# A streaming encoder layer: x of the first tile in float32, x of the second tile projected in the first mixer, and weights converted in another order

## The chip, the cores and the metric

The kernel runs on the 8 cores of one Trainium2 chip. Each core handles one stream: 4096 new frames of a prompt and 64 frames of a running (sample) stream. The metric is the device time of the slowest core, in microseconds.

## What is computed

One layer on 1024-wide frames. One combined projection feeds two mixers, their outputs go through one output projection, and a gated MLP follows:

```
z, xbc, dt_raw, q, k, v = split(x @ w_in)
xbc = silu(causal_conv4(xbc)) ;  xs, B, C = split(xbc)
y = SSD(xs, dt, A, B, C, state) + D * xs         # 8 heads x 64, state 128, blocks of 64
y = gated_rms_norm(y, z)
o = band_attention(q, k, v)                      # window 128 + own chunk, ALiBi, sinks
h = LN1(2**0.25 * x + [y ; o] @ w_out)
out = LN2(2**0.25 * h + (silu(h @ w_gate) * (h @ w_up)) @ w_down)      # D_FF = 2816
```

Outputs are the rows of both streams and the new states and caches. Inputs and weights are float32 in DRAM; matmuls run in bf16.

## The kernel before, in words

**Tiles.** The prompt is cut into tiles t = 1 to 8 of 512 rows (four blocks of 128). Tile 0 is the sample stream's 64 rows and travels with tile 1. `ORDER` (from line 310) is one list of items (stage, tile, index). Each engine's program walks this one list, so every engine does its part of the items in this order. For tile t the order is: projections of t with leftovers of t-1 in between; gate/up of t-1 (`gu`, 11 items) with the convolutions of t; then the mixer of t with the down projection of t-1 (`dn`) in between. For t = 1 there is no earlier tile, so its mixer has only itself.

**Stages.** `xt` transposes x into `xT` (bf16, TensorE L666, copied out by ScalarE L933 and VectorE L1145). `z`, `q`, `x` (L687, L700), `k`, `v`, `kvo`, `dt` are the projections; `x` fills `Upre` (copies L979, L1193), and `cv`/`cs` are the convolution and its SiLU (L1000, three taps L1201 on VectorE, L1007). The mixer of a block has `sc`, `pv` (attention), `fa`, `L`, `seg`, `MT`, `ya`, `st` (SSD), `bb`, `gn` (norm), `mt` (transposes of both outputs), `oa` (output projection L849), `os`, `ob` (LayerNorm 1: L1136, GpSimd L506 to L510, L1084), `ht` (float32 transposes of h, L858). In tile 1 every `ya`, `st` and `mt` has filler ahead of it: `warm(pt, n)` (L647) issues 3, 4 or 5 matmuls whose result is never used. `xT` and `Upre` are reused in the mixer as scratch (`PT`, `xdte`, `xsD`; `decay`, `MT`), so the next tile's x can't be there until the mixer is over.

**Weights.** They come in 43 pieces of 128 x 2048: z 0 and 1, q 2 and 3, k/v 4, x 5 to 8, gate/up 9 to 30, down 31 to 42. They pass through a ring of 6 slots (512 KB each in bf16), in the order of `LOADS`. A load waits until the piece 6 loads earlier is used. Only GpSimd's queue can cast from float32. The nine projection pieces of tile 1 are cast from `wp` into slots (`load_cast`, L524) and stored to `wscr` in DRAM by SP (L468). Gate/up and down pieces are cast from DRAM to DRAM (`convert`, L502): ten after the rows of tile 2, then six slot loads on GpSimd's queue (L532), then twelve more, and the down pieces one per `gu` item of tile 1. All other loads go from `wscr` on SP's queue (L464).

**x.** Tile 1 is read twice: as bf16 rows into `hT` (`xb`, L537) on GpSimd's queue for the transposes, and as float32 rows into `hb` on SP's queue (L475) for the residual, after the nine stores. The sample rows come as bf16 (L544) and float32 (L479).

**PSUM.** Projections rotate over banks 0 to 3 (`dense`), mixer stages over pairs (2,3), (4,5), (6,7) (`two`).

The lines that the change and the prediction's steps touch are those, and `piece_here`, `used`, `first_projections` and the loop that builds `ORDER`.

## Time and profile before

| | us |
|---|---|
| median of 3 runs | 1707.55 (1706.39 to 1708.84) |
| profiled execution, span of its slowest core (5) | 1703.7 |
| spans of the 8 cores | 1697.9 to 1703.7 |
| TensorE busy | 1574.3 (92%) |
| VectorE busy | 975.6 (57%) |
| ScalarE busy | 600.9 (35%) |
| GpSimd busy | 491.8 (29%) |

Every query below is of core 5 and counts microseconds from the start of its span. A row of waits names who waited, for whom, how long in all, how often and the longest. A timeline row has a start, a duration, the engine and line, and in brackets the idle time before it. A DMA row has the size of one and the time from issue to landing.

### The profile page before, as it was taken

How to read it: one execution, taken by the hardware profiler on the slowest of the kernel's cores; microseconds unless marked ns; L12 is line 12 of the kernel's file. 1: busy time of each engine (PE TensorE's matmuls, PEld its weight loads, DVE VectorE, ACT ScalarE, POOL GpSimd, SP SyncE). 2: the span in 40 equal slices, each digit the busy share in tenths (PEclk: the TensorE clock that was granted, in tenths of full speed). 3: DMA queues.
4: the chain of work that ended last, by engine and by line, in shares of the span. 5: the costliest groups of instructions: out<-in, count | busy, mean ns of one | idle time of the engine just before them, and what ended most of it. 6: DMA issues, size and time to landing. Idle time of an engine off the chain costs nothing.

```text
span 1703.7 us, 32205 instructions; the slowest of 8 cores (1697.9 to 1703.7 us)
## 1 busy us (share of the span) xinstructions
PE 1574.3 (92%) x11118; PEld 956.5 (56%) x11118; DVE 975.6 (57%) x1503; ACT 600.9 (35%) x974; POOL 491.8 (29%) x517
## 2 busy tenths in 40 slices
PE   3778779999999999999999999999999999997996
PEld 2444535577546764576546754576446764575455
DVE  2638237384575847485566747485656737486114
ACT  2455313342433342343433443343333443343210
POOL 1222023010740147001820146011810155012803
PEclk9889989999999999999999999999999999998998
DMA  9899979922546235623555255613553245512533
GB/s 185 188 157 179 123 173 198 208 69 100 181 157 180 72 137 186 203 83 115 183 169 144 72 172 175 192 69 125 186 195 106 80 163 177 169 69 81 198 118 118
DMA packets 68376, 249.43 MB, mean 146 GB/s; under 512 B 8310, under 2 KB 8566, under 8 KB 67484
## 3 DMA queue, kind: packets, MB, share of 16 engines
q1 hardware_dynamic: 54368, 193.71, 35.4%
q0 software_dynamic: 13552, 53.11, 17.2%
q8 instruction: 96, 1.57, 0.4%
q14 instruction: 60, 0.49, 0.1%
q10 hardware_dynamic: 300, 0.55, 0.1%
HBM read 257.49 MB, written 39.87 MB: 175 GB/s over the span
## 4 chain that ended last, share of the span: by engine, by line
PE 81%; DVE 6%; DMA 5%; issue 4%; ACT 2%; POOL 1%; DVEq 0%; ACTq 0%; SPq 0%; POOLq 0%
PE bank L879 35%; PE bank L911 16%; PE bank L700 8%; PE bank L849 6%; PE bank L687 3%; DMA sb_slot<-wscr 3%; PE bank L858 2%; DMA sb_hT<-x 1%; PE bank L773 1%; PE bank L758 1%; PE bank L762 1%; DVE sb_F L1201 1%; PE bank L793 1%; PE bank L719 1%; PE bank L666 1%
## 5 line engine op out<-in xcount | busy, mean ns | idle before, releaser
L879 PE MATMUL bank<-sb_hT,sb_slot 128*128 128x512 bf16 x2816 | 610.7, 379 | 3.0 <-DVE sb_hT L1346 1.4
L879 PEld LDWEIGHTS bank<-sb_hT,sb_slot 128*128 128x128 bf16 x2816 | 274.6, 98 | 333.1 <-issue 4.1
L911 PE MATMUL bank<-sb_slot,sb_act 128*128 128x256 bf16 x2816 | 332.6, 274 | 5.7 <-DVE sb_act L1366 3.2
L911 PEld LDWEIGHTS bank<-sb_slot,sb_act 128*128 128x128 bf16 x2816 | 273.2, 99 | 52.4 <-issue 13.0
L1366 DVE TENSOR_TENSOR sb_act<-sb_sgf,bank 128x512 bf16<-128x512 f32 x176 | 118.3, 684 | 260.7 <-PE bank L879 248.8
L1201 DVE SCALAR_TENSOR_TENSOR sb_F<-sb_pre,sb_cf,sb_F 128x512 f32<-128x512 bf16 x192 | 243.4, 1269 | 19.5 <-ACT sb_F L1000 6.1
L1101 ACT ACTIVATE sb_sgf<-bank 128x512 f32<-128x512 f32 x176 | 105.1, 597 | 405.7 <-PE bank L879 365.1
L700 PE MATMUL bank<-sb_xT,sb_slot 128*128 128x512 bf16 x768 | 178.5, 390 | 27.5 <-DMA sb_slot<-wscr 16.4
L514 POOL TENSOR_TENSOR sb_hb<-sb_hb,sb_cf 128x1024 f32<-128x1024 f32 x61 | 152.1, 2493 | 25.6 <-ACT sb_hb L1112 24.9
L516 POOL TENSOR_TENSOR sb_hb<-sb_hb,sb_cf 128x1024 f32<-128x1024 f32 x61 | 151.9, 2490 | 9.0 <-POOL sb_hb L514 0.4
L700 PEld LDWEIGHTS bank<-sb_xT,sb_slot 128*128 128x128 bf16 x768 | 76.2, 100 | 118.9 <-issue 38.0
L849 PE MATMUL bank<-sb_wout,sb_mix 128*128 128x512 bf16 x528 | 119.3, 379 | 0.7 <-DVE sb_sgf L1281 0.5
L584 POOL TENSOR_SCALAR sb_rms<-sb_rss 128x2 f32<-128x2 f32 x33 | 6.3, 191 | 386.0 <-ACT sb_gn L1073 386.0
L506 POOL TENSOR_SCALAR sb_l_ve<-sb_l_mv 128x1 f32<-128x1 f32 x66 | 15.9, 241 | 346.5 <-DVE sb_l_mv L1138 345.3
L1337 DVE SCALAR_TENSOR_TENSOR sb_hb<-sb_hb,bank 128x1024 f32<-128x1024 f32 x32 | 39.1, 1221 | 94.9 <-PE bank L849 94.9
L1381 DVE SCALAR_TENSOR_TENSOR sb_hb<-sb_hb,bank 128x256 f32<-128x256 f32 x128 | 52.8, 416 | 60.2 <-PE bank L911 59.6
L537 POOL DMA_DIRECT2D sb_hT<-x x32 | 17.4, 554 | 236.0 <-PE bank L879 236.0
L849 PEld LDWEIGHTS bank<-sb_wout,sb_mix 128*128 128x128 bf16 x528 | 51.5, 98 | 57.3 <-issue 2.1
L1136 DVE BATCH_NORM_STATS2 sb_l_st<-sb_hb 128x6 f32<-128x512 f32 x128 | 81.7, 680 | 1.5 <-issue 1.1
L1193 DVE CAST sb_pre<-bank 128x512 bf16<-128x512 f32 x32 | 22.1, 692 | 99.9 <-PE bank L700 99.9
L1031 ACT ACTIVATE sb_xT<-bank 128x1024 bf16<-128x1024 f32 x64 | 65.7, 1026 | 11.1 <-PE bank L762 11.0
L1079 ACT COPY sb_mix<-bank 128x1024 bf16<-128x1024 bf16 x33 | 33.3, 1010 | 101.9 <-PE bank L840 101.9
(215 smaller groups left out, 1828.9 us busy)
## 6 DMA issues: line engine op xcount, KB each, us to landing
sb_slot<-wscr SPq DMA_DIRECT2D x297, 512.0 KB, 4.2
sb_hb<-x SPq DMA_DIRECT2D x32, 512.0 KB, 9.7
y<-sb_hb POOLq DMA_DIRECT2D x32, 512.0 KB, 4.0
wscr<-wp POOLq DMA_DIRECT2D x30, 512.0 KB, 67.5
sb_slot<-wscr SPq DMA_DIRECT2D x32, 384.0 KB, 5.0
sb_hT<-x POOLq DMA_DIRECT2D x32, 256.0 KB, 8.5
sb_slot<-wp POOLq DMA_DIRECT2D x9, 512.0 KB, 23.0
wscr<-sb_slot SPq DMA_DIRECT2D x9, 512.0 KB, 9.9
```

Source lines behind the costliest of these rows:

```text
L514: e.tensor_tensor(out=dst[:], in0=dst[:], in1=cfc(gcol, 1024), op=ALU.mult).then_inc(mine, 1)
L516: e.tensor_tensor(out=dst[:], in0=dst[:], in1=cfc(bcol, 1024), op=ALU.add).then_inc(mine, 1)
L700: m = e.matmul(pt[:, 0:T], sl[:, kc, cols(cc)], xT[:, kc, :] if t else xT_s[:, kc, :], start=kc == 0, stop=kc == 7)
L849: m = e.matmul(bank(k + dh), mix[par][:, kc, :], wout[:, kc, dh * 512:(dh + 1) * 512], start=kc == 0, stop=kc == 7)
L879: m = e.matmul(pt, sl[:, kc, cols(jj)], hT[:, kc, :], start=kc == 0, stop=kc == 7)
L911: m = e.matmul(pt[:, 0:256], act_b[:, f, cols(b)], w_, start=f == 0, stop=f == 21)
L1031: e.activation(out=PT[g].rearrange("p a b -> p (a b)"), in_=pair(k), func=AF.Exp, scale=0.125).then_inc(EV[("sc", t, i)][0], 1)
L1101: e.activation(out=sg[jj], in_=bank(BK[("gu", t, j, 0)]), func=AF.Silu).then_inc(EV[("gu", t, j, 0)][0], 1)
L1136: e.bn_stats(out=s["st"][:, hh * 6:(hh + 1) * 6], in_=src[:, hh * 512:(hh + 1) * 512]).then_inc(mine, 1)
L1201: e.scalar_tensor_tensor(out=acc[a][:, 0:T], in0=pre_of(t)[:, i, k:k + T], scalar=cf[:, CW + i * 4 + k:CW + i * 4 + k + 1], in1=acc[a][:, ...
L1366: e.tensor_tensor(out=act_b[:, j, :], in0=sg[jj], in1=bank(BK[("gu", t, j, 1)]), op=ALU.mult).then_inc(EV[("gu", t, j, 1)][0], 1)
L1381: e.scalar_tensor_tensor(out=h, in0=h, scalar=ALPHA, in1=bank(BK[("dn", t, u)])[0:p1, 0:256], op0=ALU.mult, op1=ALU.add).then_inc(EV[("dn" ...
```

## The change

- Tile 1 and the sample rows are transposed from float32: their only load is now the one into `hb` and `hbS`, first on SP's queue. The transposes go to a pair of banks and the copies out of PSUM read 1024 float32 elements. `xb_s` is gone. Constants are loaded in smaller parts, the attention bias `cb` and the states later.
- Projections of tiles 0 and 1 use all 8 banks. The convolutions start after the second x piece and are spread through the other projections; z comes before q in the loads (`FIRST`).
- In the mixer of tile 1 the scratch that lay in `xT` and `Upre` moves to the rows of tile 2 (`hb[0]`), which are loaded later. So tile 2's transposes (`xt`) and x projections (`xc`, eight items of eight matmuls) go into this mixer, ahead of the first ten `ya`, `st` and `mt`. The filler of `ya`, `st` and `mt` is taken out (that of `dtb` stays).
- Tile 2's projections are then only k, v, dt, q, z, in this order, and its pieces are loaded in the order `SECOND`, all on SP's queue.
- The 22 gate/up pieces are converted by `cvt` items: two ahead of the mixer of tile 1, one after each `seg`, `bb` and `os` in it, the rest at its end. Down pieces aren't converted in DRAM: in tile 1 they are cast into their slots by `ld` items after the last use of the slot, and SP stores them to `wscr` (`keep`).

The core of the diff:

```diff
-FIRST = (5, 6, 7, 8, 4, 2, 3, 0, 1)
+FIRST = (5, 6, 7, 8, 4, 0, 1, 2, 3)
+SECOND = (5, 6, 7, 8, 4, 2, 3, 0, 1)
+AHEAD = tuple(range(P_G, P_D))
...
+        early = [h[:].bitcast(BF16) for h in (hb[0][0], hb[0][1], hb[0][3])]
+        PT_e = [early[0][:, 1024 * i:1024 * (i + 1)].rearrange("p (a b) -> p a b", a=2) for i in range(2)]
...
         def projections(t):
             out = [("kvh", t, 0)]
+            if t == 2:
+                return out + [("k", t, 0), ("v", t, 0), ("dt", t, 0), ("q", t, 0), ("q", t, 1), ("z", t, 0), ("z", t, 1)]
...
+            out = [("kvh", 1, 0), ("hal", 0, 0), ("hal", 1, 0)] + both("x", 0)
+            out += both("x", 1) + conv_of(0) + both("x", 2) + conv_of(1) + both("x", 3) + conv_of(2)
+            out += both("k") + conv_of(3) + both("v") + [("dt", 1, 0), ("ini", 0, 0), ("kvo", 0, 0)] + conv_of(4)
+            out += both("z", 0) + conv_of(5) + both("z", 1) + conv_of(6) + both("q", 0) + conv_of(7)
+            out += [("halo", 0, 0), ("halo", 1, 0), ("cs", 1, 7)] + both("q", 1)
...
+                if t == 1:
+                    ahead = [("cvt", 1, w) for w in AHEAD]
+                    ORDER += ahead[:2]
+                    ahead = ahead[2:]
+                    between = [[("xt", 2, 0), ("xt", 2, 1)], [("xt", 2, 2), ("xt", 2, 3), ("hal", 2, 0)]]
+                    between += [[("xc", 2, c)] for c in range(8)]
+                    mixed = []
+                    for item in main:
+                        if item[0] in ("st", "ya", "mt") and between:
+                            mixed += between.pop(0)
+                        mixed.append(item)
+                        if item[0] in ("seg", "bb", "os") and ahead:
+                            mixed.append(ahead.pop(0))
+                    main = mixed + sum(between, []) + ahead
...
+        for n in range(P_G, len(LOADS)):
+            if cast_here(n):
+                ORDER.insert(ORDER.index(last_use(*LOADS[n - RING])) + 1, ("ld", 1, n))
...
+            e.dma_start(out=cf[:, 0:128], in_=cf_d[:, 0:128]).then_inc(d_id, 16)
             e.dma_start(out=hbS[0:64, :], in_=xs_d[:, :]).then_inc(d_xs, 16)
             load_x(1)
...
+                if not cast_here(n):
+                    load(n)
+                if n - 2 >= P_G and cast_here(n - 2):
+                    keep(n - 2)
...
-            def dense(key, n=1):
+            def dense(key, n=1, of=4):
                 rot["dense"] += 1
-                return bank(claim([rot["dense"] % 4], key, n))
+                return bank(claim([rot["dense"] % (8 if key[1] < 2 else of)], key, n))
...
+                elif st == "xc":
+                    if i == 0:
+                        for c in range(4):
+                            e.wait_ge(*EV[("xt", t, c)])
+                    piece_here(e, t, P_X + i // 2)
+                    sl = slots[slot_of(t, P_X + i // 2)]
+                    pt = dense(("x", t, i), 1, 2)
+                    for kc in range(8):
+                        m = e.matmul(pt, sl[:, kc, cols(i % 2)], xT[:, kc, :], start=kc == 0, stop=kc == 7)
+                    m.then_inc(pe_x, 1)
...
-                    if t < 2:
-                        warm(pt, 3)
                     e.wait_ge(dve_MT, no("MT", t, i))
-                    e.matmul(pt, ident_b, xsD[par], start=True, stop=False)
+                    e.matmul(pt, ident_b, xsD_of(t, par), start=True, stop=False)
```

## Rows read from the trace of the kernel before

**Rows 1.** the page: the span and the 40 slices

```profile
span 1703.7 us, 32205 instructions; the slowest of 8 cores (1697.9 to 1703.7 us)
...
PE   3778779999999999999999999999999999997996
...
GB/s 185 188 157 179 123 173 198 208 69 100 181 157 180 72 137 186 203 83 115 183 169 144 72 172 175 192 69 125 186 195 106 80 163 177 169 69 81 198 118 118
```

**Rows 2.** stretches: length, busy of PE, PEld, DVE, ACT, POOL, granted clock, DMA, GB/s

```profile
27.92:96.15 68.23, 51.94 (x417) 34.25 (x415) 34.55 (x72) 29.91 (x61) 11.81 (x23) 0.87 0.94 191
96.15:168.93 72.78, 58.19 (x394) 28.99 (x392) 51.34 (x92) 42.98 (x94) 17.32 (x34) 0.91 1.02 168
128.87:141.29 12.42, 11.31 (x85) 5.66 (x83) 10.88 (x20) 7.98 (x18) 2.03 (x5) 1.00 1.04 166
168.93:238.89 69.96, 50.00 (x336) 29.11 (x333) 18.05 (x31) 17.69 (x27) 9.60 (x13) 0.85 0.96 137
238.89:325.30 86.41, 86.40 (x704) 44.73 (x704) 47.33 (x57) 25.14 (x47) 25.18 (x18) 1.00 0.85 198
```

**Rows 3.** waits, 0 to 240: who for whom, us, times, longest

```profile
DVE sb_pre L1193 <- PE bank L700: 38.8, 8, 13.3
POOL sb_l_ve L506 <- DVE sb_l_mv L1138: 38.0, 5, 19.0
...
PE bank L700 <- DMA sb_slot<-wscr: 16.4, 3, 8.0
```

**Rows 4.** DMA issues of the whole run, then of 0:12, 12:40, 40:60, 95:110, 180:200

```profile
sb_cf<-cf SPq DMA_DIRECT2D x1, 2048.0 KB, 75.0
...
sb_cf<-cf SPq DMA_DIRECT2D x1, 560.0 KB, 7.7
...
sb_slot<-wp POOLq DMA_DIRECT2D x6, 512.0 KB, 27.9
...
sb_slot<-wp POOLq DMA_DIRECT2D x1, 512.0 KB, 17.1
...
sb_slot<-wp POOLq DMA_DIRECT2D x2, 512.0 KB, 8.3
...
wscr<-wp POOLq DMA_DIRECT2D x12, 512.0 KB, 89.4
...
sb_slot<-wscr SPq DMA_DIRECT2D x5, 512.0 KB, 39.4
```

**Rows 5.** timeline of TensorE, projections: start, duration, [idle before]

```profile
24.46 3.62 PE L666 MATMUL bank<-sb_cb,sb_hT 128*128 128x128 bf16 x32 [13.44 <-DMA sb_hT<-x]
...
34.91 1.89 PE L700 MATMUL bank<-sb_xT,sb_slot 128*128 128x512 bf16 x8
41.50 3.52 PE L700 MATMUL bank<-sb_xT,sb_slot 128*128 128x512 bf16 x8 [4.70 <-ACT sb_act L979]
```

**Rows 6.** shapes of VectorE, 0 to 240: count, busy, mean ns, idle before

```profile
L1337 DVE SCALAR_TENSOR_TENSOR sb_hb<-sb_hb,bank 128x1024 f32<-128x1024 f32 x4 | 4.9, 1222 | 15.4 <-PE bank L849 15.4
```

**Rows 7.** timeline of TensorE, projections of tile 2

```profile
184.18 3.62 PE L849 MATMUL bank<-sb_wout,sb_mix 128*128 128x512 bf16 x16
...
196.69 0.63 PE L858 MATMUL bank<-sb_cf,sb_hb 128*128 128x128 f32 x4 [0.26 <-ACT sb_hb L1084]
...
198.94 1.04 PE L858 MATMUL bank<-sb_cf,sb_hb 128*128 128x128 f32 x8
...
213.61 6.22 PE L700 MATMUL bank<-sb_xT,sb_slot 128*128 128x512 bf16 x16 [8.02 <-DMA sb_slot<-wscr]
```

**Rows 8.** timelines of the first mixer: filler on TensorE; then VectorE

```profile
132.79 1.04 PE L647 MATMUL bank<-sb_cb 128*128 128x512 bf16 x4
...
170.79 0.88 DVE L1313 SCALAR_TENSOR_TENSOR sb_gn<-sb_F,sb_rrs,sb_cf 128x256 bf16<-128x256 f32 x2 [0.77 <-POOL sb_rrs L587]
```

**Rows 9.** timeline of TensorE, down stage of tile 1

```profile
328.55 5.21 PE L911 MATMUL bank<-sb_slot,sb_act 128*128 128x256 bf16 x33 [1.17 <-DMA sb_slot<-wscr]
...
408.99 2.59 PE L913 MATMUL bank<-sb_slot,sb_act_s 128*64 128x256 bf16 x22
```

More of the change, by code:

```diff
@@ L345, in build @@
             before_stage = {"dtb": 3, "ya": 1, "oa": 1, "pv": 1, "mt": 3}
-            xts = [("xt", t + 1, c) for c in range(4)] if t + 1 < NT else []
+            xts = [("xt", t + 1, c) for c in range(4)] if t > 1 and t + 1 < NT else []
             if t < NT:
@@ L405, in piece_here @@
             n = load_no[(max(t, 1), w)]
-            if n < P_G + RING:
-                e.wait_ge(d_first[w], 16 if n < P_G else 32)
+            loads = [cast_here(m) for m in range(n % RING, n + 1, RING)]
+            if loads[-1]:
+                e.wait_ge(d_cast[n % RING], 16 * sum(loads))
             else:
-                e.wait_ge(d_slot[n % RING], slot_sum[n])
+                e.wait_ge(d_slot[n % RING], 16 * (len(loads) - sum(loads)))
         def used(t, w):
@@ L928, in act_program @@
                     e.wait_ge(pe_xt, no("xt", t, i))
[L929 removed]
+                    pt = pair(BK[("xt", t, i)]) if t < 2 else bank(BK[("xt", t, i)]).bitcast(BF16)
                     if t == 0:
@@ L991, in act_program @@
                                         in_=tl[125:128, :] if t else tl[61:64, :]).then_inc(d_tail, 16)
+                elif st == "xc" and i % 2 == 0:
+                    if i == 0:
+                        e.wait_ge(dve_hal, t + 1)
+                    e.wait_ge(pe_x, XN[(t, i)])
+                    e.copy(out=Upre[:, i, 3:515], in_=bank(BK[("x", t, i)])).then_inc(EV[("x", t, i)][0], 1)
                 elif st == "cv":
```

252 lines of the change are left out of this document (137 added, 115 removed).

## The prediction

> **What bounds the kernel now.** I read in this order. The page's 40 slices [rows 1]: from the sixth slice on TensorE is busy in nines, and only the first five (213 us) have holes, and the rows of stretches give a granted clock of 0.85 to 0.91 for them and DMA engines busy at 0.94 or more [rows 2]. The change touches almost only that stretch, so I cut it into four stages by the timeline of TensorE and asked for busy times in each [rows 2]. Projections of tiles 0 and 1, 27.92 to 96.15: 68.2 us, TensorE busy 51.9. The first mixer to its last `st`, 96.15 to 168.93: 72.8 us, VectorE busy 51.3. Projections of tile 2 to the first gate/up matmul, 168.93 to 238.89: 70.0 us, TensorE busy 50.0, clock 0.85. Gate/up of tile 1: 86.4 us and TensorE busy all of it. Then the waits before 240 us [rows 3]: TensorE lost 16.4 us to slots loaded from `wscr`. The timeline adds [rows 5]: 13.4 us for `sb_hT<-x` (x as bf16), and gaps in the projections like the 4.70 us behind a ScalarE copy that stood behind convolution steps. VectorE lost 38.8 us to L1193 waiting for TensorE: it isn't the bound of the projections. The DMA list [rows 4] says why slots were late: plain loads on SP's queue beside queued casts of GpSimd take long (five loads issued in 180 to 200: 39.4 us; the rest of `cf`, 2 MB: 75.0 us).
>
> **Part 1, start of the projections.** Before, x comes as bf16 through GpSimd's queue, behind one piece, and the first transposes of tile 1 start at 24.46 [rows 5], the first x matmul at 27.92, where the first stretch begins [rows 2]. After, `hbS` and four 512 KB rows go first on SP's queue beside six cast pieces. Low bound: `cb` and the first `cf` (1.1 MB) landed 7.7 us after issue in the same first microseconds [rows 4]; 2.36 MB at that pace is 16 us, so 18. High bound: the 75.0 us of `cf` for 2 MB, but here only six casts can be ahead, as the seventh waits for TensorE. These six landed after 27.9 us in the median [rows 4], and with the last some 10 us later x can't be later than 40. I take 27: six casts and x write 5.5 MB together, which is 29 us at the 188 GB/s of the page's second slice [rows 1], and x needn't wait for the last cast. Transposes in float32: eight of L858 take 1.04 us and four 0.63 [rows 7], so 0.11 us each; 40 of them are 4.4 us, against 3.62 for the 32 of tile 1 in bf16 [rows 5]. With the wider copies out of PSUM (1.2 us each by the nearest row of 1024 float32 elements [rows 6]) the first x matmul is at about 27 + 5.5 = 32.5, 4.6 later than now (-5 to +12).
>
> **Part 2, the projections.** TensorE's busy time stays 51.9 minus what ran at the low clock. Eight matmuls took 3.52 us where 1.89 is usual [rows 5], twice in the stage, so 3.3 us of it is clock. The idle 16.3 us (68.2 less 51.9) come from the 4-bank rotation and from the convolutions standing between x pieces; now 8 banks rotate and the convolutions are spread over k, v, z, q. VectorE has 34.6 us busy in the stage [rows 2]; with 50 us of TensorE beside it, it stays below. Pieces: the seventh to ninth casts are issued when x0, x1, x2 are done, 8.3 us to landing [rows 4], and needed 25 us later: hidden. So 50 + 2 us of leftover waits, against 68.2. End of stage: 32.5 + 52 = 84.5, against 96.15: 11.6 gained (3 to 19).
>
> **Part 3, the mixer.** Added ahead of the first ten `st`, `ya`, `mt` items: four transpose groups (a quarter of 3.62 at most, [rows 5]) and eight `xc` of eight 128x512 matmuls (1.89 less the overlap, 1.75 each, 14 us, [rows 5]), with copies of 512 elements at half the price of 1024 [rows 6], 0.5 to 0.7 on either engine. Removed: 3, 4 and 5 filler matmuls per block (12 x 0.22 = 2.6 us; four take 1.04 with the tail of the last). A block takes 12.4 us now (128.87 to 141.29), of which TensorE 11.3 busy, 8.7 without filler [rows 8]; VectorE 10.9 [rows 2]. Blocks three and four get three `xc` each: 8.7 + 5.2 = 13.9 for TensorE, and VectorE waits for `ya` and `st` behind them, so about +3 each; the next gets two, +1.5; the first ones have idle TensorE time and pay about 0. I add 1 for copies: +7.5 before the transposes' own old place, and take 6, as `ya` no longer stands behind filler in the last blocks (bounds 0 and +20). Who is behind: the `ya` of each block, then its `gn` and the next `mt`. The 22 converts are now issued between `seg`, `bb`, `os` items on GpSimd; in between GpSimd waits for VectorE (38.0 us in five times, [rows 3]), so nothing is late by it. Mixer end: 84.5 + 72.8 + 6 = 163.3.
>
> **Part 4, projections of tile 2.** Now z, q, k, v, x and the tail of the mixer take 70.0 us. After: last `mt` at +3.0 (its `gn` ends at 171.67, 2.7 us after 168.93, [rows 8]), k to +5.7, `oa` to +9.2 (3.45), v and dt to +11.8. The first `ht` waits for the LayerNorm of the last block: `oa` ended at 187.64 and `ht` began at 196.69 [rows 7], so 9.0 after `oa`, +18.2: a new wait of 6.4 us, hidden before by q. Then `ht` 8 x 0.5, `hts` 0.7, two q and two z of 3.5 and 3.8: 19.3, +37.5. After a wait of 8.02 us sixteen matmuls took 6.22 instead of the 3.62 of sixteen others [rows 7]: 2.6 more, +40. Against 70.0: 30 gained (20 to 33). It consists of x moved away (14), its slot waits (16.4), its low clock (4), the transposes (2), less the new wait.
>
> Are the slots there? Pieces of tile 2 are loaded during the mixer: with converts queued a load costs 39.4 / 5 = 8 us, so `cf` and nine loads (6.8 MB) need some 100 us from 66 to 166, and q is due at 163.3 + 19 = 182. Twelve converts had 89.4 us to landing at the middle [rows 4], so one takes 5 to 6; 22 from 86 end near 207, gate/up starts at 163.3 + 40 = 203.3 and wants the last pair 75 us later. Hidden, with 16 us to spare at the loads.
>
> **Part 5, gate/up and down of tile 1.** Gate/up is 86.4 before and after. Its nine converts leave. Down pieces are now cast into slots: the first two are issued after `gu` 8, the next two 7.85 us before the end, beside 2 MB of x for tile 2 and the stores back. At 8.3 us a cast the third piece, wanted 1.3 us after the first `dn`, is late by 0 to 6; the stall there is 1.17 now [rows 9]. I take +2. Later pieces have a quarter of the 83 us from 328.55 to 411.6 [rows 9] as lead, 20.7 us for three casts; they overlap, and at the 5 to 6 us of a convert they are 15 to 18: hidden. From there all is as before.
>
> **Sum.** 11.6 - 6 + 30 - 2 = 33.6 off the profiled 1703.7, so 1670; the median of the runs is 1707.55, 3.85 above that span, so about 1674.
>
> A rule of the Trainium skill speaks against taking out filler: in "TensorE: Matmul & The Clock Gate", section "HAM oscillation — how this bites in real kernels", idle gaps of TensorE put the array back to its slow clock. The rows agree (3.52 against 1.89 us behind a gap of 4.70, [rows 5]), and by it the mixer would be the second rival below. "DMA: Bandwidth & Descriptors", section "Queues, rings and completion order", says that a DMA engine takes turns between its queue rows packet by packet; by equal turns x would land near my low bound, and the sum would be 9 us better; the 75.0 us of `cf` speak for less than an equal share.
>
> **Rivals.** (a) The plain queue starves. x lands at 40 instead of 27, and the loads for q and z are late by as much as the 8.02 us stall seen now: 13 + 8 less, gain 13, 1695. For it: the 39.4 and 75.0 [rows 4]; against: only six casts can be ahead of x.
> (b) The mixer gets cold and long. Without filler, gaps of `mt` and `ya` let the clock fall as in the stage's beginning; if half of the stage's 58.2 us of TensorE work [rows 2] falls to the low clock it takes 29 us more, a third of it on the path, +10; and the `xc` cost 10 where I take 6: gain 20, 1688.
> (c) Slower. The down pieces: a slot is cast only after its last `dn`, its store back, and GpSimd's turn. A cast took 8.3 us to landing at the end of the pieces, 17.1 before, 27.9 in the first pack of six [rows 4]. At 17.1 three are 51 against a lead of 20.7: 30.6 late before the third and the fourth quarter, 61 in all, so 1735. It decides from (20.7 + 33.6/2)/3 = 12.5 us per cast. Against it: nothing else is queued there by then.
> (d) Better: x lands at 18 and the blocks absorb `xc`: 9 + 6 more, 1659.
>
> **How the numbers follow.** Forecast (1664 to 1684) 0.58; (a) 0.15; (b) 0.10; (c) 0.07, slower; (d) 0.07; 0.03 that gains and stalls cancel within 0.2% (what can be told from no change here). The range takes in (a) almost whole, (b) and (d): 1656 to 1694. Faster 0.90, same 0.03, slower 0.07.
>
> **What would show it.** In the trace after: first x matmul near 32; no wait on a ScalarE copy over 2 us in the projections; first `dtb` near 85; blocks of 15 us where `xc` stands; a wait of 6 us before the first `ht` of tile 1; first gate/up matmul near 203; under 4 us lost before the first `dn`; equal length from there. Wrong would be: any wait of TensorE for `sb_slot<-wscr` over 5 us before gate/up, a first gate/up matmul after 220, or a stretch from gate/up to the end that differs by over 5 us.

## The result, and the profile after

The changed kernel takes 1696.65 us (median of 4 runs, 1695.58 to 1697.93) against 1707.09 for the kernel before beside it (1706.39 to 1708.84): ratio 0.9931, 95% interval 0.9915 to 0.9948. It is faster, by 10.4 us, a third of the forecast gain of 33.6. The time also lies outside the forecast range of 1656 to 1694. The profiled execution spans 1696.7 us on its slowest core, again core 5 (before: 1703.7, [rows 1]); every view below is of that core unless another is named. In some executions cores of a die run at a lower granted clock for a while and take longer: times are medians without those in which a whole die did, and single cores that did (0 and 1 in e2 and e16, 2 and 3 in e3, 0 to 3 in e12, at 0.81 or less for over 100 us and up to 24 us longer) are left out of the ranges below.

First the page, the lines of [rows 1]:

```profile
span 1696.7 us, 32072 instructions; the slowest of 8 cores (1688.7 to 1696.7 us)
PE   2769779999999999999999999999999999997996
GB/s 226 154 176 128 123 155 147 214 117 146 192 182 120 82 176 164 193 69 137 183 200 94 112 159 162 180 93 114 191 202 83 121 142 164 165 70 81 199 130 106
```

TensorE's first and third slices are emptier than before (2 for 3, 6 for 7), the fourth is fuller (9 for 8), and from the fifth on no digit differs. So the difference has to be looked for early, in the stages up to the end of gate/up of tile 1 (317 us). The stretches answer to [rows 2]: projections of tiles 0 and 1, the mixer, one of its blocks, tile 2's projections, gate/up of tile 1. Columns: length, busy us of PE, PEld, DVE, ACT, POOL, granted clock, DMA share, GB/s.

```profile
40.66:102.38 61.72, 48.60 (x414) 33.50 (x413) 35.30 (x72) 28.95 (x61) 7.82 (x15) 0.88 0.91 172
102.38:180.90 78.52, 61.81 (x431) 32.43 (x432) 54.63 (x98) 46.31 (x100) 13.80 (x28) 0.91 0.79 140
151.32:165.66 14.34, 13.50 (x95) 6.95 (x96) 12.28 (x22) 9.97 (x22) 3.63 (x8) 1.00 0.80 130
180.90:225.01 44.11, 29.84 (x236) 20.26 (x235) 15.26 (x24) 13.34 (x19) 16.92 (x21) 0.90 1.04 129
225.01:317.06 92.05, 89.03 (x704) 45.32 (x704) 37.44 (x56) 25.12 (x47) 16.48 (x10) 0.97 0.61 163
```

| us, core 5 | before | predicted | after |
|---|---|---|---|
| first x matmul | 27.92 | 32.5 | 40.66 |
| projections | 68.2 | 52 | 61.7 |
| mixer | 72.8 | 78.8 | 78.5 |
| tile 2 to the first gate/up matmul | 70.0 | 40 | 44.1 |
| gate/up | 86.4 | 86.4 | 92.05 |
| rest, to the end of the span | 1378.4 | 1380.4 | 1379.6 |

The misses of 8.2, 9.7, -0.3, 4.1, 5.6 and -0.8 us add up to 26.7 within their rounding, which is the profiled 1696.7 less the 1670 of the prediction's sum. Nothing is left over. Where each comes from is in the waits before 240 us (who, for whom, us in all, times, longest), as [rows 3]:

```profile
ACT L993 <- DMA sb_cf<-cf: 34.0, 1, 34.0
DVE sb_mst_r L1203 <- DMA sb_cf<-cf: 29.8, 1, 29.8
PE bank L725 <- DMA sb_hb<-x: 20.4, 1, 20.4
...
PE bank L951 <- DMA sb_slot<-wscr: 9.8, 2, 6.8
...
ACT sb_pre L1051 <- issue: 9.4, 1, 9.4
...
PE bank L741 <- DVE sb_act L1247: 5.9, 1, 5.9
```

**Start.** Timeline of TensorE, as the first line of [rows 5]:

```profile
29.16 3.35 PE L725 MATMUL bank<-sb_cf,sb_hb 128*128 128x128 f32 x16 [20.36 <-DMA sb_hb<-x]
37.23 3.65 PE L725 MATMUL bank<-sb_cf,sb_hb 128*128 128x128 f32 x16 [4.71 <-ACT sb_act L1003]
40.66 1.85 PE L766 MATMUL bank<-sb_act,sb_slot 128*128 128x128 bf16 x16
```

x was there at 29.16, two us later than forecast. Then TensorE filled its banks and stood for 4.71 us, because nobody copied them out: ScalarE's first instruction waited until 34.0 for a constant in the second part of `cf`, which stands behind 2.25 MB of x and sample rows on SP's queue. The clock counts too. After the long idle the sixteen float32 transposes of each row start 0.21 us apart; in the first row the spacing drops to 0.11 at its end, at 32.1, and the second row runs at a granted clock of 0.50. The next listing has both prices for eight of the same shape: 1.94 us at 197.18, at a granted clock of 0.50, and 1.04 at 204.27, at 1.00.

**Projections.** ScalarE's timeline around the 12 KB store to `conv_s` that it issues itself, after and then before:

```profile
60.59 8.87 ACTq L1062 DMA_DIRECT2D conv_s<-sb_act  x1
69.56 0.59 ACT L1051 CAST sb_pre<-bank 128x512 bf16<-128x512 f32 x1 [9.36 <-issue]
```

```profile
63.47 0.50 ACTq L990 DMA_DIRECT2D conv_s<-sb_act  x1
```

The same instruction took 0.50 us before and 8.87 now. TensorE meets it as two holes, 4.99 and 5.86 us, before `ini`:

```profile
72.88 0.45 PE L738 MATMUL bank<-sb_cf,sb_kvtok 128*128 128x128 f32 x1 [4.99 <-ACT sb_act L1036]
79.18 1.08 PE L741 MATMUL bank<-sb_cf,sb_sbuf_s 128*128 128x128 f32 x4 [5.86 <-DVE sb_act L1247]
```

**Tile 2 and gate/up.** Timeline of TensorE, as [rows 7], on to the second gate/up item:

```profile
197.18 1.94 PE L930 MATMUL bank<-sb_cf,sb_hb 128*128 128x128 f32 x8 [4.67 <-ACT sb_hb L1161]
198.91 5.51 PE L766 MATMUL bank<-sb_xT,sb_slot 128*128 128x512 bf16 x16
204.27 1.04 PE L930 MATMUL bank<-sb_cf,sb_hb 128*128 128x128 f32 x8
...
225.01 9.54 PE L951 MATMUL bank<-sb_hT,sb_slot 128*128 128x512 bf16 x32 [6.77 <-DMA sb_slot<-wscr]
...
238.50 1.67 PE L951 MATMUL bank<-sb_hT,sb_slot 128*128 128x512 bf16 x7 [3.02 <-DMA sb_slot<-wscr]
```

The wait for the LayerNorm before the first `ht` is there (4.67, forecast 6.4), and no piece of q or z is late. But both first gate/up items wait for their slots, and the 32 matmuls behind the hole take 9.54 us, where 7.07 is usual at full clock. The DMA list says why; columns are the size of one and the median us from issue to landing, stretches 160:180, 180:190, 190:200 and 200:210, as [rows 4]:

```profile
sb_slot<-wscr SPq DMA_DIRECT2D x1, 512.0 KB, 40.5
...
wscr<-wp POOLq DMA_DIRECT2D x7, 512.0 KB, 26.5
...
wscr<-wp POOLq DMA_DIRECT2D x2, 512.0 KB, 43.1
sb_slot<-wscr SPq DMA_DIRECT2D x1, 512.0 KB, 32.5
...
sb_slot<-wscr SPq DMA_DIRECT2D x2, 512.0 KB, 30.6
```

One load among converts takes 30 to 40 us, and seven converts are issued together at 187.10, at the mixer's end; the last two of them (189.60 and 190.07) stand in the list of 190:200 with 43.1 us, and the last lands at 235.7. In the mixer the DMA engines had time to spare: their share is 0.79 there and 1.04 behind it.

**Down.** As [rows 9], third `dn` piece:

```profile
321.25 2.56 PE L983 MATMUL bank<-sb_slot,sb_act 128*128 128x256 bf16 x22 [0.90 <-DMA sb_slot<-wp]
```

### The profile page after: what moved, and what is told of

Its sections match the earlier page's. It is cut to its first block, busy times and chain, and to the rows that moved or that the text cites. A ratio compares the mean times of both kernels' runs of the same rounds, so it can differ in the third digit from the quotient of the medians.

```text
span 1696.7 us, 32072 instructions; the slowest of 8 cores (1688.7 to 1696.7 us)
## 1 busy us (share of the span) xinstructions
PE 1560.5 (92%) x11058; PEld 954.5 (56%) x11058; DVE 966.4 (57%) x1502; ACT 599.0 (35%) x974; POOL 485.1 (29%) x506
## 3 DMA queue, kind: packets, MB, share of 16 engines
q0 software_dynamic: 12928, 48.78, 16.2%
## 4 chain that ended last, share of the span: by engine, by line
PE 82%; DVE 6%; DMA 4%; issue 4%; ACT 2%; POOL 1%; ACTq 1%; SPq 0%; DVEq 0%; POOLq 0%
PE bank L951 35%; PE bank L983 16%; PE bank L766 8%; PE bank L921 7%; PE bank L753 3%; DMA sb_slot<-wscr 2%; PE bank L930 2%; DMA sb_cf<-cf 2%; PE bank L851 1%; PE bank L836 1%; PE bank L840 1%; PE bank L795 1%; PE bank L871 1%; PE bank L732 1%; DMA sb_slot<-wp 1%
## 5 line engine op out<-in xcount | busy, mean ns | idle before, releaser
L951 PE MATMUL bank<-sb_hT,sb_slot 128*128 128x512 bf16 x2816 | 613.2, 380 | 12.1 <-DMA sb_slot<-wscr 9.8
L1281 DVE SCALAR_TENSOR_TENSOR sb_F<-sb_pre,sb_cf,sb_F 128x512 f32<-128x512 bf16 x192 | 233.1, 1214 | 17.9 <-ACT sb_F L1077 4.3
L766 PE MATMUL bank<-sb_xT,sb_slot 128*128 128x512 bf16 x704 | 158.4, 382 | 0.0
L766 PEld LDWEIGHTS bank<-sb_xT,sb_slot 128*128 128x128 bf16 x704 | 69.4, 99 | 79.6 <-issue 2.5
L1417 DVE SCALAR_TENSOR_TENSOR sb_hb<-sb_hb,bank 128x1024 f32<-128x1024 f32 x32 | 39.1, 1221 | 86.7 <-PE bank L921 86.7
L1461 DVE SCALAR_TENSOR_TENSOR sb_hb<-sb_hb,bank 128x256 f32<-128x256 f32 x128 | 52.9, 417 | 62.2 <-PE bank L983 61.4
L921 PEld LDWEIGHTS bank<-sb_wout,sb_mix 128*128 128x128 bf16 x528 | 51.7, 98 | 59.7 <-issue 5.3
L610 POOL DMA_DIRECT2D sb_hT<-x x28 | 15.3, 560 | 221.0 <-PE bank L951 221.0
L1108 ACT ACTIVATE sb_xT<-bank 128x1024 bf16<-128x1024 f32 x56 | 57.6, 1028 | 11.1 <-PE bank L840 11.0
```

The source lines that it names most:

```text
L766: m = e.matmul(pt[:, 0:T], sl[:, kc, cols(cc)], xT[:, kc, :] if t else xT_s[:, kc, :], start=kc == 0, stop=kc == 7)
L921: m = e.matmul(bank(k + dh), mix[par][:, kc, :], wout[:, kc, dh * 512:(dh + 1) * 512], start=kc == 0, stop=kc == 7)
L951: m = e.matmul(pt, sl[:, kc, cols(jj)], hT[:, kc, :], start=kc == 0, stop=kc == 7)
L1108: e.activation(out=PT_of(t, g).rearrange("p a b -> p (a b)"), in_=pair(k), func=AF.Exp, scale=0.125).then_inc(EV[("sc", t, i)][0], 1)
L1281: e.scalar_tensor_tensor(out=acc[a][:, 0:T], in0=pre_of(t)[:, i, k:k + T], scalar=cf[:, CW + i * 4 + k:CW + i * 4 + k + 1], in1=acc[a][:, ...
L1461: e.scalar_tensor_tensor(out=h, in0=h, scalar=ALPHA, in1=bank(BK[("dn", t, u)])[0:p1, 0:256], op0=ALU.mult, op1=ALU.add).then_inc(EV[("dn" ...
```

## Experiments

All are edits of the changed kernel. Positions without a core named are the range over the 8 cores of the profiled execution. In these ranges gate/up ends before the last sample rows, 0.9 us earlier than in the table above (85.5 there is the table's 86.4). Ratios are to the kernel before on the same chip. Four chips were used, and the kernel before takes 1701.9 us beside e1 to e4, 1708.3 beside e0, e6, e9 and e10, 1704.3 beside e5, e7, e11 and e12, and 1703.4 beside e13 to e16, so that times can be compared within such a group only. The changed kernel itself was run in the second group alone, as a control (e0):

> The changed kernel itself, unaltered, beside the three others on the same chip: the measure for them. Expected: 0.993 of the kernel before, the first score matmul at 99 to 103, the first gate/up matmul at 221 to 225, end of gate/up at 313 to 318.

It gave 1698.06 us, ratio 0.9944 (0.9928 to 0.9959); first score matmul at 100.1 to 102.8, first gate/up at 221.2 to 225.2, end of gate/up at 313.8 to 316.4.

### 1. Constants ahead of x

```diff
+            e.dma_start(out=cf[:, 128:L1G], in_=cf_d[:, 128:L1G]).then_inc(d_cf, 16)
             load_x(1)
-            e.dma_start(out=cf[:, 128:L1G], in_=cf_d[:, 128:L1G]).then_inc(d_cf, 16)
```

> The changed kernel with one edit: the 496 KB of cf that ScalarE and VectorE wait for go ahead of the x rows on SP's queue. Theory (the x rows stand ahead of cf): in the changed kernel cf landed at 34.0 us, ScalarE did nothing before, and TensorE lost 4.7 us between the transposes. With cf ahead, ScalarE starts by about 10 us, the 4.7 us wait is gone, x lands some 2 us later (496 KB of 2.9 MB), and the first x matmul starts at 37 to 38 instead of 40.66: 2 to 4 us off the whole. Rival (x's own landing at 29 is what counts): the first x matmul stays at 40 or later and the time does not move.

1693.27 us, ratio 0.9956 (0.9931 to 0.9980). That is no better than the 0.9931 of the changed kernel on its chip, so the time alone shows no gain, and only the positions can be read. TensorE's timeline, core 0:

```profile
33.11 6.28 PE L725 MATMUL bank<-sb_cf,sb_hb 128*128 128x128 f32 x32 [24.51 <-DMA sb_hb<-x]
39.22 1.06 PE L766 MATMUL bank<-sb_act,sb_slot 128*128 128x128 bf16 x16
```

The hole of 4.71 is gone, but x lands 4 us later, since 0.5 MB more is ahead of it. The first x matmul is at 37.5 to 39.2, against 39.3 to 40.9 in the profile after: 1.8 us. So of the 4.7 us that were lost to `cf` behind x, some 2 can be won by the order of the two: both must land before the first matmul. It also shows the float32 transposes in one row: 32 in 6.28 us, 0.2 each, where the prediction had 0.11. They follow an idle of 24.51 us and start 0.21 us apart up to 38.3, then 0.11.

### 2. ScalarE's store

The first edit issues the store in the `so` item, 50 us later:

```diff
-                        if i == 3:
+                        if i == 3 and t:
...
+                        if t == 0:
+                            e.wait_ge(*EV[("tail", 0, 3)])
+                            e.dma_start(out=convs_d[:, :], in_=tail_s[61:64, :]).then_inc(d_tail, 16)
                         e.wait_ge(dve_so, no("so", t))
```

> The changed kernel with one edit: the 12 KB store conv_s is issued by ScalarE at the item `so` of the first mixer instead of in the middle of the convolutions. In the changed kernel this issue occupied ScalarE from 60.59 to 69.56, and the convolutions, the copies of k and v and `ini` on TensorE (4.99 and 5.86 us of waits) stood behind it. Theory: the issue is slow there because the queues are full at that time; moved to a time with less traffic it takes about 0.5 us, the two waits on TensorE shrink to under 4 us together, the first score matmul comes 6 to 9 us earlier (93 to 96 instead of 102.38), and the kernel gets about 6 us faster. Rival: VectorE's and ScalarE's convolution work itself is the bound of this stage; then the waits move to other places and the gain is under 2 us.

1694.17 us, ratio 0.9941 (0.9922 to 0.9959). The projections shrink from 59.7 to 62.6 us to 52.9 to 55.1, which is the 52 of the prediction plus 1 to 3, and the first score matmul moves to 91.5 to 94.4. The issue itself, core 5:

```profile
113.39 0.50 ACTq L1135 DMA_DIRECT2D conv_s<-sb_act  x1
```

So some 7 us of the stage were lost to one 12 KB store. Of TensorE's two holes one is gone, and 3.4 us are left of the other. In the time it shows less: cores 2 to 7 span 1680.1 to 1685.1 us, but cores 0 and 1, with a granted clock of 0.75 in the mixer, 1693.1 and 1688.6. The next three ask why it took so long. Is it the load of `w_out` (2 MB in bf16) and the rows of tile 2, issued just ahead of it on GpSimd's queue? They were issued at the first convert instead:

```diff
-                    e.dma_start(out=wout[:].rearrange("p k c -> p (k c)"), in_=w_out_d[:, :]).then_inc(d_wout, 16)
-                    load_rows(2)
...
+                    if i == P_G:
+                        e.dma_start(out=wout[:].rearrange("p k c -> p (k c)"), in_=w_out_d[:, :]).then_inc(d_wout, 16)
+                        load_rows(2)
```

> The changed kernel with one edit: the 4 MB read of w_out and the four rows of tile 2 are issued by GpSimd at the first convert (about 85 us) and no longer at 58 to 61 us, just ahead of the 8.9 us issue of conv_s by ScalarE. Theory (ScalarE's issue waits because GpSimd's w_out transfer has just taken the DMA engines): with w_out away conv_s is issued in under 1 us, and the first score matmul comes at 92 to 96; the output projection and the transposes of tile 2 then wait for w_out and the rows, so the whole may be slower. Rival (the issue is slow for another reason, such as SP's stores or the casts of the last pieces): it stays at 6 us or more.

The issue still takes 4.5 to 6.9 us on the eight cores (6.5 to 9.3 in the changed kernel): less traffic shortens it and doesn't remove it. The mixer then waits for `w_out` and x (82.6 to 88.2 us), and the time is 1700.52, ratio 0.9951 (0.9910 to 0.9991). Another engine at the same time, and the same engine at another time:

```diff
             for n in range(2, P_G):
+                if n == 8:
+                    e.wait_ge(*EV[("tail", 0, 3)])
+                    e.dma_start(out=convs_d[:, :], in_=tail_s[61:64, :]).then_inc(d_tail, 16)
                 keep(n)
```

> The 12 KB store of the sample stream's convolution tail to conv_s is issued by SyncE ahead of its last piece store, at the same time of the run (near 61 us) at which ScalarE issued it and stood still for 8.87 us. If it is something of ScalarE's own (its queue, its own instructions) SyncE's issue takes 0.3 to 0.7 us. If it is the state of the DMA engines near 60 us, SyncE stands 5 to 9 us, as it did in the cb issue at 16.55 (7.50 us). In both cases ScalarE is free, so the two waits of TensorE of 4.99 and 5.86 us go and the first score matmul is at 91 to 95, as with the late store (91.5 to 94.4).

> The same 12 KB store issued by ScalarE at the sample stream's first q item, some 20 to 25 us later, still in the projections, before the casts of the mixer. If any issue of ScalarE's that comes while stores of pieces and casts share the DMA engines stands still, it takes 4 to 9 us again and the projections end at 98 to 103. If it is the stretch near 60 us alone (when the row load of w_out, four x loads, a cast and a piece store are all under way), it takes about 0.5 us and the projections end at 92 to 95.

SyncE's queue, core 0 of the first, then ScalarE's of the second, same core:

```profile
58.90 0.33 SPq L560 DMA_DIRECT2D conv_s<-sb_act  x1
```

```profile
83.80 0.54 ACTq L1030 DMA_DIRECT2D conv_s<-sb_act  x1
```

SyncE needs 0.33 to 1.10 us at 58 to 60, on the eight cores; ScalarE needs 0.50 to 0.54 at 84 to 86. So neither the store nor the state of the DMA engines alone makes it long, nor does ScalarE as such: only ScalarE's issue near 60 in the changed kernel does (in the kernel before it took 0.50 to 0.58 at 61 to 63 on every core). In both, the projections take 52.9 to 55.0 us. The times, one run each, are 1689.34 and 1709.29 beside 1703.36 before; in the second cores 0 and 1 alone span over 1690 us (1705.9 and 1708.1). What meets at 60? The DMA queues of the changed kernel, cut into halves of a microsecond, show on all eight cores two packets of queue 14, kind instruction, inside the long issue. Columns: queue, packets, MB, share; core 5, 67.0 to 67.5:

```profile
q14 instruction: 2, 0.02, 15.0%
```

The issue ends at 69.46 there; on core 3 the last is at 67.5 and the issue ends at 69.70, on core 1 at 64.0 and 66.35. On every core the end comes 1.7 to 2.5 us after the start of the half that holds the last one, and in e11, where the issue is shorter, 1.7 to 2.5 us after the start of the last one. In the kernel before, core 5 has no such packet between 52 and 92 us. "DMA: Bandwidth & Descriptors" of the Trainium skill, section "Queues, rings and completion order", calls row 14 the runtime's own and lists refills among its uses. The likely reading is thus that ScalarE's issue waits for its own refill of instructions, which stands among casts in the DMA engines. No run here isolates that: with the store moved away the same packets come at 61 to 66 and stop nothing, which a wait of the issue alone would explain. That part is argued, not shown.

### 3. Inside the mixer

Tile 2's x projections back behind z, the rest as changed:

```diff
-SECOND = (5, 6, 7, 8, 4, 2, 3, 0, 1)
+SECOND = (4, 2, 3, 0, 1, 5, 6, 7, 8)
...
-                    between += [[("xc", 2, c)] for c in range(8)]
```

> The changed kernel with one part undone: the eight x projections of tile 2 stand behind z in its projections again, instead of in the first mixer (its transposes stay in the mixer; the filler stays out; the pieces are loaded in the order k/v, q, z, x). Theory (TensorE's work in the mixer lengthens it and leaves the projections): mixer 79 down to 71 to 74 us, last `st` to first gate/up up by 14 us and the four x pieces must come through slots before the first gate/up pieces, so their loads, issued at 190 and later beside the last converts, cost waits of 8 us and more as in the kernel before: 10 to 18 us slower than the changed kernel. Rival (the start of gate/up hangs on DMA alone): it stays within 4 us, as the x projections fill time in which TensorE waits for slots.

1706.43 us, ratio 0.9991 (0.9982 to 1.0001): 8.4 us above the control, no gain is left. The mixer takes 74.8 to 75.8, some 3.5 less; tile 2 takes 60.0 to 65.2 against 42.5 to 44.2, some 19 more: 14 of it the projections, the rest waits for their slots (core 7):

```profile
212.23 3.57 PE L781 MATMUL bank<-sb_xT,sb_slot 128*128 128x512 bf16 x8 [7.23 <-DMA sb_slot<-wscr]
228.47 3.57 PE L781 MATMUL bank<-sb_xT,sb_slot 128*128 128x512 bf16 x8 [9.64 <-DMA sb_slot<-wscr]
```

Gate/up is 85.9, 5.7 less, as its slots have 14 us more. So the `xc` move carries 8.4 of the control's 10.3 us (1708.33 to 1698.06): 14 us of TensorE work for 3.5 us of mixer. In this kernel the mixer has neither filler nor x projections, and its granted clock is 0.82 to 0.89 on the eight cores, where the control has 0.87 to 0.91. Now the filler of `ya`, `st` and `mt` put back (`warm(bank(k), 4)` and so on, as before):

> The changed kernel with one part undone: the 3, 4 and 5 filler matmuls ahead of `ya`, `st`, `mt` are back in the first mixer. Theory (TensorE is near its bound there): each of the blocks with `xc` (14 us now) takes up to 2.6 us more, the mixer 83 to 87 instead of 79. What that does to the whole hangs on the slots: gate/up starts 2 to 6 us later. Rival (filler keeps the clock up): the granted clock of the mixer rises from 0.91 towards 1.0, the mixer stays at 79 or falls.

1699.20 us, ratio 1.0005 (0.9952 to 1.0058), too wide to tell it from the changed kernel's 0.9931; the stages say more. The mixer takes 84.4 to 87.6, which is 6 to 9 us longer; TensorE is busy for 71.9 us of it (core 0, 62.0 in the control), and its granted clock is 0.94 for 0.91 (0.90 to 0.96 on the eight cores). Gate/up then takes 86.7 to 88.2 instead of 90.7 to 92.6, because the slots come at the same time, and the spans (1691.0 to 1697.5) are those of the control (1691.5 to 1696.7). The filler costs 6 or more in its stage, and as long as the slots set gate/up's progress nothing of it reaches the end. Last, four banks for the projections instead of eight:

```diff
-                return bank(claim([rot["dense"] % (8 if key[1] < 2 else of)], key, n))
+                return bank(claim([rot["dense"] % of], key, n))
```

> The changed kernel with one part undone: the projections of tiles 0 and 1 rotate over four banks instead of eight (and x of tile 2 over its two, as now). Theory (the eight banks let TensorE run ahead of the copies, and `ini` then meets banks still held): the 4.99 and 5.86 us waits at `ini` go, but as many or more come among the x, k and v pieces; first score matmul within 2 us of 101. Rival (eight banks carry the gain): four give the old stalls of 4 to 5 us per x piece and the first score matmul at 106 or later.

Projections 59.3 to 62.2 (changed kernel 59.7 to 62.6), 1695.74 us, ratio 0.9942 (0.9892 to 0.9992). Among the x pieces, where the kernel before lost 4.70 and 4.13 us, TensorE waits once, for 0.46 us, on every core: with four banks those holes are gone too, so it is not the eight banks that removed them. Beside the holes of ScalarE's store (8.06 us on core 2), which are 4.81 and 2.53 there in place of 4.99 and 5.86, no more can be seen; whether eight banks help once the store is out of the way was not tried.

### 4. Where the converts stand

Ten converts ahead of the mixer instead of two:

```diff
-                    ORDER += ahead[:2]
-                    ahead = ahead[2:]
+                    ORDER += ahead[:10]
+                    ahead = ahead[10:]
```

> The changed kernel with one edit: ten instead of two of the 22 converts are issued ahead of the first mixer, so that none is left for its end. In the changed kernel the DMA engines were busy 0.62 to 0.66 between 100 and 142 us, seven converts went out together at 187, and the slot loads issued behind them took 26 to 32 us, so that the first gate/up matmul waited 6.77 and the next group 3.02 us. Theory (late converts delay the loads): the converts finish by about 200, the loads issued after 191 take under 10 us, both waits vanish and with them the slow clock of the first gate/up group (9.54 instead of 7.07): 9 to 12 us faster. Rival (the total of DMA work up to gate/up is the bound): the loads for the x pieces of tile 2 come late instead, TensorE waits in the mixer, and the gain is under 3 us.

1695.15 us, ratio 0.9968 (0.9945 to 0.9991). Gate/up now runs in 85.3 to 85.5 without a hole. But tile 2 takes 46.8 to 49.7, since the z pieces come late (core 2):

```profile
210.90 5.89 PE L766 MATMUL bank<-sb_xT,sb_slot 128*128 128x512 bf16 x16 [8.92 <-DMA sb_slot<-wscr]
```

The wait moved and did not shrink. Then the other way, 14 gate/up pieces converted and the last eight cast into their slots:

```diff
-AHEAD = tuple(range(P_G, P_D))
+AHEAD = tuple(range(P_G, P_D - 8))
```

> The changed kernel with one edit: only the first 14 gate/up pieces are converted in DRAM; the last 8 are cast straight into their slots during gate/up of tile 1, as the down pieces are, and stored from there. Nothing is left for the end of the mixer. Theory (late converts delay the loads): the loads after 191 us take under 12 us, the waits of 6.77 and 3.02 us before gate/up vanish, 8 to 11 us faster. A cast into a slot took 9.9 us to landing in the median, with two wanted per 7.85 us and six slots: no wait from those. Rival: casts into slots are issued only when the slot is free, wait for GpSimd's LayerNorm work of 5 us per block, and come late: TensorE then waits 2 to 5 us per group in the last four groups of gate/up, and the gain is lost again.

1695.07 us, ratio 0.9957 (0.9941 to 0.9973). Tile 2 takes 37.1 to 37.8 and gate/up 85.5 to 87.8, as with no slot late at all, and gate/up ends at 299.5 to 304.2, some 12 us sooner. The rest then takes 1387 to 1389 us instead of 1376 to 1381. GpSimd's waits before 1000 us and TensorE's timeline, core 7:

```profile
POOL sb_slot L604 <- DMA wscr<-sb_slot: 44.5, 4, 17.2
```

```profile
316.80 4.39 PE L983 MATMUL bank<-sb_slot,sb_act 128*128 128x256 bf16 x22 [8.34 <-DMA sb_slot<-wp]
```

A slot that was cast can only be cast again after its store back, and GpSimd stands in that wait with the down pieces behind it (the changed kernel has no such wait on this core): this is the mechanism of rival (c) at some 9 us, brought about by eight more cast slots. So eight converts were kept as converts and put between the first four gate/up items, two each:

```diff
+                late = [("cvt", 1, w) for w in AHEAD[14:]]
+                for i in range(4):
+                    at = gu.index(("gu", 1, i)) + 1
+                    gu[at:at] = late[2 * i:2 * i + 2]
...
-                    ahead = [("cvt", 1, w) for w in AHEAD]
+                    ahead = [("cvt", 1, w) for w in AHEAD[:14]]
```

> The changed kernel with one edit: only 14 of the 22 gate/up converts are issued ahead of and in the first mixer, the last eight after the first four `gu` items of tile 1, two each, still from DRAM to DRAM. In the run with ten converts ahead the first gate/up matmul stayed at 224 to 228 whatever was moved earlier, and in the run with 14 converts and the rest cast into slots it came at 214 to 218, but 9 us were lost after gate/up. Theory (what is converted before gate/up sets its start, and the DMA engines are half idle in the first half of gate/up): the first gate/up matmul at 214 to 218, no wait over 1.5 us in gate/up (86 us), the rest 1376 to 1379 as in the changed kernel: 8 to 10 us faster than it. Rival: the converts in gate/up make the slot loads there slow (20 us and more as before gate/up), TensorE waits in gate/up, and less than 4 us are left.

1693.93 us, ratio 0.9918 (0.9899 to 0.9936), 4.1 us below the control; spans 1685.0 to 1691.0. Tile 2 is at 37.1 to 37.4 and the rest at 1377 to 1378; gate/up takes 92.3 to 94.9. What was given back there is the next thing to mend.

### 5. Together

> The changed kernel with three edits together: cf ahead of x, conv_s issued at `so`, the last eight converts after the first four `gu` items. If each removes a wait of its own they add: first score matmul at 89 to 92, last `st` at 167 to 171, first gate/up matmul at 204 to 208, end of gate/up at 290 to 295, 20 us below the changed kernel and about 0.982 of the kernel before. If the DMA engines' total work before gate/up is the bound (rival), the slot loads of z and q or of the first gate/up pieces are late now, gate/up starts at 212 or later, and 8 us or more of the sum are missing.

> The changed kernel with cf ahead of x, conv_s at `so`, and the converts spread by what the DMA engines have free: six ahead of the first mixer (instead of two), ten in it, none at its end, and the last six one by one after the first six `gu` items (not two at a time after the first four). With two at a time TensorE still lost 13.7 us to slot loads in the middle of gate/up. Theory (a burst of converts is what delays the loads): the first gate/up matmul at 204 to 210 as there, gate/up 86 to 89 us instead of 95, 5 to 8 us faster than that run, about 0.984 of the kernel before. Rival (the sum of converts and loads is too much, however it is spread): z, q or the first gate/up piece waits 5 us and more, or gate/up stays at 92 and more.

> The three mends together, taken again on the same chip as the spread casts: constants ahead of x, the tail's store late, fourteen casts in the mixer and eight after the first four gate/up items, two each. Last time ratio 0.9871. Expected ratio 0.986 to 0.988, span of the slowest core 1680 to 1687, one wait of TensorE for a slot of over 10 us in gate/up, since the last eight casts come in pairs just ahead of their loads.

> Six casts ahead of the mixer, ten in it, the last six one for each gate/up item. If a load is slow because casts are queued in bunches ahead of it, spreading them takes the wait in gate/up away: gate/up in 85.3 to 88, its end at 293 to 302, spans 1670 to 1680 and a ratio of 0.980 to 0.985. If it is only the number of bytes that must move ahead of the last pair, it comes out as the kernel with pairs, 0.986 to 0.988.

The mends of 1, 2 and 4 together gave 1685.99 us, ratio 0.9871 (0.9856 to 0.9887). That is 12.1 us below the control where 20 were expected: gate/up starts at 207.7 to 210.0 but takes 92.4 to 102.0 us and ends at 301.3 to 309.6. On another chip (e14) they gave 1683.20, ratio 0.9878 (0.9864 to 0.9891). The spread order differs in the converts only: six ahead, ten in the mixer, and the last six one for each gate/up item.

```diff
+                for i, w in enumerate(AHEAD[16:]):
+                    gu.insert(gu.index(("gu", 1, i)) + 1, ("cvt", 1, w))
...
-                    ahead = [("cvt", 1, w) for w in AHEAD]
-                    ORDER += ahead[:2]
-                    ahead = ahead[2:]
+                    ahead = [("cvt", 1, w) for w in AHEAD[:16]]
+                    ORDER += ahead[:6]
+                    ahead = ahead[6:]
```

Its first run (e12) gave 1691.50, ratio 0.9912 (0.9880 to 0.9944), with spans of 1669.7 to 1677.5 on cores 4 to 7; cores 0 to 3, with a granted clock of 0.74 to 0.75 in the mixer, have 1685.3 to 1691.4. Taken again beside e14 (e13) it gave 1677.02 us, ratio 0.9842 (0.9827 to 0.9856), the best of all. Spans of its cores:

```profile
core 0: 1669.8 us, clock 0.986
...
core 2: 1678.1 us, clock 0.986
...
core 7: 1668.1 us, clock 0.986
```

Gate/up takes 85.5 to 87.4 on seven cores and 92.5 on core 2, where e14 has 90.4 to 94.7, and ends at 291.8 to 300.3. Core 2 has the one wait for a slot over 1.5 us that is left:

```profile
237.21 8.23 PE L953 MATMUL bank<-sb_hT,sb_slot 128*128 128x512 bf16 x31 [5.94 <-DMA sb_slot<-wscr]
```

Both orders move the same bytes, and the intervals of the ratios don't meet, so the place of the converts is worth 0.36%, or 6.2 us. The spread order also starts with four more of them ahead of the mixer and has two fewer in gate/up; bunching and the earlier start weren't told apart.

## Why the prediction missed

**Part 1, the start: 8.2 us late, a wait left out and a price from the wrong clock.** The landing of x was forecast well (27 against 29.16; the equal turns of "DMA: Bandwidth & Descriptors" in the Trainium skill, section "Queues, rings and completion order", which would have had it near 18, aren't seen). What failed is "the first x matmul is at about 27 + 5.5": the step looked at TensorE and x only. It left out that ScalarE and VectorE, which must empty the banks, wait for the second part of `cf`, which the diff put behind x: 4.71 us. It also took 0.11 us for a float32 transpose from rows of L858 that ran at full clock. Here the transposes follow 20 us without work, and all but the last few of the first row start 0.21 us apart; 32 at 0.21 instead of 0.11 are some 3 us more. The bf16 row beside it was of no help: its 3.62 us for 32 is also a price at the low clock, since eight of the same line take 0.61 at 168.93. The transposes and copies took 11.5 us instead of 5.5 (6.1 in e1, where the banks are emptied in time).

**Part 2, the projections: 9.7 us short.** The step that failed is "50 + 2 us of leftover waits": it has no term for one issue of 12 KB on ScalarE's queue, which took 0.50 before and 8.87 now. Without it the stage takes 52.9 to 55.1 (e2, e15, e16) for the forecast 52. Naming "the 4-bank rotation" as a source of the idle time wasn't borne out: e7 has four banks and is no slower.

**Part 3, the mixer: the sum right, its terms not.** 78.5 for 78.8. The stretch to the first `oa` grew by 2.2 us where the forecast had about 0, the next two blocks by 1.6 and 1.8 (12.4 to 14.0 and 12.6 to 14.3) where it had 3 each, the one after by nothing where it had 1.5. That these come to 5.7 for the 6 that were taken is in part luck. Rival (b) did not come about: the granted clock of the stage is 0.91 before ([rows 2]) and after. But that does not show that filler is without effect, since the x projections stand where the filler stood: with neither the clock is 0.82 to 0.89 (e6), with both 0.90 to 0.96 (e5). What e5 shows is that filler costs more in the stage, 6 to 9 us, than the clock gives back. Its price was put a little low, 2.6 us a block: the filler of e5's five blocks keeps TensorE busy for 16.2 us (core 0), and its busy time grows by 9.9 in all. The clock rule of "TensorE: Matmul & The Clock Gate" in the Trainium skill, section "HAM oscillation — how this bites in real kernels", by which idle gaps put the array back to its slow clock, shows at the slot wait (9.54 us for 32 matmuls behind 6.77 idle) and in the mixer as well, where the sixteen matmuls below take 3.61 in the blocks at full clock:

```profile
174.07 0.38 PE L910 MATMUL bank<-sb_cb,sb_gn 128*128 128x128 bf16 x4 [2.49 <-DVE sb_gn L1393]
...
176.20 4.91 PE L921 MATMUL bank<-sb_wout,sb_mix 128*128 128x512 bf16 x16
```

**Part 4, tile 2: the work right, the cover wrong.** Without slot waits the stage takes 37.1 us (e4, e9), which is under the 40 forecast. The sentence that failed is "with converts queued a load costs 39.4 / 5 = 8 us". The 39.4 us of [rows 4] is what each of five loads took, and when the loads come one by one, each set free by a used slot, each still takes 15 to 40 (one of them 4.3, issued at 134.90 with one convert under way). Dividing is right for a burst that is wanted as a whole; it is wrong for a load whose issue depends on a slot just used. So "hidden, with 16 us to spare" held for q and z, and the first gate/up slots were 6.77 us late. "22 from 86 end near 207" failed too: it lets one convert follow another, but three were issued at 85 to 87 and the next at 125, as the items of the mixer came up, and the last landed at 235.7. By itself that needs no wait: in e13 the last lands at 235 to 239 on the eight cores, and seven of them wait under 1.5 us at a time in gate/up. What seems to count is what is queued ahead of a load.

**Part 5: gate/up 5.6 long, down right.** The same slots: 3.02 more of waiting, and about 2.5 for the item that runs at the lower clock behind the first hole. Down was costed at 2 us and came to 0.8 less than that; the first stall is 0.90. So small a difference can't be told from none, as the rest differs by 5 us from core to core in either kernel (1374.4 to 1379.6 after, 1374.9 to 1378.4 before). Rival (c) did not come about in the change, though e4 shows it exists.

Rival (a) named a time, 1695, close to the result. Its mechanism was half there. The queue of plain loads did starve, but it was the constants behind x, not x, and the slots of gate/up, not those of q and z. It had 0.15; since it rested on the same 39.4 and 75.0 that part 4 divided, it deserved more. Nor did the range, up to 1694, take in its 1695. The signs listed beforehand as those of a wrong forecast did come: a wait for `sb_slot<-wscr` over 5 us, a first gate/up matmul after 220, and a stretch from gate/up to the end that differs by over 5 us (1471.7 for 1464.8).

With the three mends (e13) the kernel gains 26.3 us on its chip (1703.36 to 1677.02) of the forecast 33.6. Its spans of 1668 to 1678 look like the 1670 of the sum, but this chip runs the kernel before some 4 us faster, and the terms still differ: the first x matmul is 5 to 7 us later than forecast and tile 2 takes 37 us for 40.

## What to carry to other kernels

When a load is moved ahead of others on a queue, list everything that now stands behind it and which engine needs that first; here the copies' constants, landing 5 us after x, set the start. Price matmuls that follow a long wait by rows that follow one too. Price a transfer that a just freed buffer sets off by its full time to landing, never by a burst's time over its count, and spread the bulk transfers beside it rather than issue them in packs: the same bytes in a better order, spread and begun earlier, were worth 6.2 us (1677.0 against 1683.2). Keep stores of an engine that is on the path off its own queue, or put them where it has slack.

## What was not expected of the hardware

- One 12 KB store issued by ScalarE held it for 6.5 to 9.3 us on all eight cores, while the same store issued by SyncE at that time took 0.33 to 1.10, and by ScalarE 24 or 53 us later 0.50 to 0.54. Why is argued only.
- SyncE's issue of `cb` (544 KB) took 7.50 us at 16.55, and 7.0 to 8.9 on every core of the changed kernel, e1 and e15; in the kernel before it took 0.38 at 1.07. It stood in nobody's way, and its cause was not looked into.
- A single 512 KB load took 15.3 us in the median at 100 to 149 us, 20.8 at 149 to 160, 40.5 at 160 to 180 and 30.6 at 200 to 210, beside converts on GpSimd's queue; over the whole run the median is 4.3.
- Float32 transposes of 128x128 start 0.21 us apart at the low level of the clock and 0.11 at full, bf16 ones 0.11 and 0.06 (L666 of the kernel before: 32 in 3.62 us at 24.46, eight in 0.61 at 168.93).
